# Turning h by accumulation in PSUM, with transposes, evictions and gates in halves

**Profiler page.** How to read it: one execution, slowest core, us unless ns; L and a number is a source line. 1 busy time by engine, 2 the same in 40 slices (tenths; PEclk the granted TensorE clock), 3 DMA queues, 4 the chain that set the end, 5 groups by cost and what they waited for, 6 DMA issues and landing times.

```text
span 406.9 us, 5376 instructions; the slowest of 8 cores (400.8 to 406.9 us)
## 1 busy us (share of the span) xinstructions
PE 333.1 (82%) x2192; PEld 145.8 (36%) x2192; DVE 150.0 (37%) x365; ACT 69.5 (17%) x127; POOL 90.2 (22%) x102
## 2 busy tenths in 40 slices
PE   7799999999999969999997799859618465566595
PEld 2688554556566323333322235423201000011121
DVE  0112776324453321101102238324799677500001
ACT  1031572024640310000011111321210000000000
POOL 0010006310100100000000000140375565666540
PEclk9999999999999987999996999997955655556689
DMA  7999999999985699999999999999499999999990
GB/s 189 303 338 344 217 306 332 337 342 337 341 305 193 213 283 300 304 348 341 345 343 348 343 352 324 329 292 356 122 298 325 329 309 334 318 352 308 319 351 33
DMA packets 22937, 123.16 MB, mean 303 GB/s; under 512 B 2688, under 2 KB 3200, under 8 KB 12800
## 3 DMA queue, kind: packets, MB, share of 16 engines
q1 hardware_dynamic: 13264, 88.53, 66.3%
q0 software_dynamic: 9216, 33.56, 25.3%
q10 hardware_dynamic: 432, 0.72, 0.8%
HBM read 122.54 MB, written 0.13 MB: 301 GB/s over the span
## 4 chain that ended last, share of the span: by engine, by line
PE 52%; DMA 19%; issue 10%; POOL 10%; DVE 6%; ACT 2%; SPq 1%; POOLq 0%; DVEq 0%
PE psum L387 21%; DMA ring<-in_stream 12%; POOL ring L1197 9%; DMA ring<-in_v,arena 6%; PE psum L429 5%; PE psum L473 5%; PE psum L394 3%; PE psum L485 2%; PE psum L403 1%; PE psum L548 1%; PE psum L539 1%; PE psum L382 1%; PE psum L614 1%; PE psum L630 1%; PE psum L591 1%
## 5 line engine op out<-in xcount | busy, mean ns | idle before, releaser
L394 PE MATMUL psum<-ring,arena 128*32 128x256 f32 x448 | 43.6, 474 | 24.6 <-DMA ring<-in_stream 8.7
L387 PE MATMUL psum<-ring,xT 128*64 128x512 f32 x256 | 61.1, 628 | 0.8 <-DVE xT L1426 0.8
L901 PE MATMUL psum<-arena 128*128 128x512 bf16 x64 | 31.2, 591 | 26.9 <-DVE ring L1621 13.7
L1621 DVE SCALAR_TENSOR_TENSOR ring<-ring,psum 128x1024 f32<-128x1024 f32 x32 | 38.6, 1220 | 8.6 <-DMA ring<-in_u,arena 7.1
L1197 POOL DMA_INDIRECT ring<-in_u,arena x32 | 32.5, 1015 | 34.3 <-issue 18.4
L387 PE MATMUL psum<-ring,arena 128*64 128x512 f32 x160 | 38.0, 596 | 0.0
L1197 POOL DMA_INDIRECT ring<-in_v,arena x32 | 32.1, 1004 | 19.8 <-issue 17.2
L429 PE MATMUL psum<-arena,ring 128*128 128x256 f32 x128 | 29.6, 385 | 3.8 <-DMA ring<-in_stream 2.1
L387 PEld LDWEIGHTS psum<-ring,xT 128*64 128x64 f32 x256 | 18.4, 144 | 36.8 <-issue 35.1
L394 PEld LDWEIGHTS psum<-ring,arena 128*32 128x32 f32 x448 | 11.7, 120 | 54.4 <-issue 21.5
L473 PE MATMUL psum<-ring,arena 128*128 128x512 f32 x64 | 29.7, 602 | 0.0
(11 more groups left out here) (341 smaller groups left out, 351.3 us busy)
## 6 DMA issues: line engine op xcount, KB each, us to landing
ring<-in_stream SPq DMA_DIRECT2D x78, 1024.0 KB, 28.6
arena<-in_x SPq DMA_DIRECT2D x1, 1024.0 KB, 16.5
arena<-in_keys SPq DMA_DIRECT2D x2, 512.0 KB, 34.8
consts<-in_consts SPq DMA_DIRECT2D x1, 985.5 KB, 21.3
arena<-in_xT SPq DMA_DIRECT2D x1, 768.0 KB, 10.1
rows<-in_rows SPq DMA_DIRECT2D x2, 384.0 KB, 30.5
ring<-in_stream ACTq DMA_DIRECT2D x1, 512.0 KB, 8.6
ring<-in_stream SPq DMA_DIRECT2D x1, 512.0 KB, 12.6
```

Of the source, the lines that this page charges most:

```text
L387: mm = mm_(bank[b][c * L:(c + 1) * L, :], lhsT, w[:, c * HALF:(c + 1) * HALF], start=first, stop=last)
L394: mm = mm_(bank[b][rs, 0:QUART], lhsT, w[:, q * QUART:(q + 1) * QUART], start=first, stop=last)
L901: mm = mm_(psum[n % 2][:, c * HALF:(c + 1) * HALF], part_sum[:, n % PAIRS, :], xparts[:, c * HALF:(c + 1) * HALF], start=True, stop=True)
L1621: V.scalar_tensor_tensor(row, row, 1.0, psum[n % 2][:, :], ALU.mult, ALU.mult, accum_out=dots[:, n:n + 1]).then_inc(S["dot_done"], 1)
```

**Timings so far.**

| | us |
|---|---|
| median of 3 runs | 409.85 (409.2 to 411.25) |
| profiled execution, own time | 408.72 |
| span of its slowest core, core 1 | 406.9 |
| spans of the eight cores | 400.8 to 406.9 |
| PE busy in the span | 333.1 (82%) |
| DVE busy | 150.0 (37%) |
| ACT busy | 69.5 (17%) |
| POOL busy | 90.2 (22%) |
| HBM read | 122.54 MB, 301 GB/s over the span |

**Computes.**

```python
mix_out = jnp.einsum('btc,cd->btd', mix, w_out[i])
h = h + rms_norm(mix_out, post_mix_norm[i])
u = jnp.einsum('btd,df->btf', rms_norm(h, pre_mlp_norm[i]), w_mlp_up[i])
y = jnp.einsum('btf,fd->btd', jnp.square(jax.nn.relu(u)), w_mlp_down[i])
h = h + rms_norm(y, post_mlp_norm[i])
e = rms_norm(jnp.einsum('bte,ed->btd', p[i], w_ple_proj[i]), ple_norm[i])
gate = jax.nn.sigmoid(jnp.einsum('btd,de->bte', h, w_ple_gate[i]))
h = h + e * gate
```

**Change tried.** The sum h + tmp*r is turned without being formed first: `turn_base` multiplies the old h with the identity into PSUM early, and `turn_rest` adds tmp times a diagonal matrix of the scales r. The turned halves go to banks 6 and 7 (6 and 5 for the mixer output) and are evicted one at a time; the next product starts on the first half. Squares, head sums, the gate and its product are in halves; ScalarE runs a one-column Silu ahead of the output. The means of squares are multiplied some tiles later, and `keep_warm` (products with zeros) has fewer repeats in three places.

```diff
+        diag_r = gsig.rearrange("p h n -> p (h n)")[:, 0:P]
...
-            keep_warm(2, 5)
-
-            n_tr = [0]
-
-            def transposed(b, src):
-                transposes(b, src, S["tr_full"])
-                n_tr[0] += 1
-                pe.wait_ge(S["xT_out"], n_tr[0])
-
-            pe.wait_ge(S["mix_done"], 1)
-            transposes(6, mixed, S["tr_full"])
-            n_tr[0] += 1
-            keep_warm(4, 5)
-            pe.wait_ge(S["xT_out"], n_tr[0])
+            keep_warm(2, 1)
+
+            def half_done(half, turn):
+                pe.wait_ge(S["xT_out"], 2 * turn + half + 1)
+
+            def turned(turn, k):
+                if k % 4 % 2 == 0 and k < 4:
+                    half_done(k // 2, turn)
+                return kview(xT, k)
+
+            for half, b in enumerate((6, 5)):
+                pe.wait_ge(S["turn_in"], half + 1)
+                for j in range(2):
+                    mm = nc.tensor.transpose(bank[b][:, j * P:(j + 1) * P], tr_rows(mixed, 2 * half + j), ident)
+                mm.then_inc(S["tr_full"], 1)
+            keep_warm(1, 1)
+
+            def turn_base():
+
+                for j in range(4):
+                    mm_(bank[6 + j // 2][:, j % 2 * P:(j % 2 + 1) * P], tr_rows(h, j), ident, start=j % 2 == 0, stop=False)
+
+            def turn_rest(half, by):
+                for j in range(2):
+                    mm = mm_(bank[6 + half][:, j * P:(j + 1) * P], tr_rows(tmp, 2 * half + j), by, start=False, stop=j == 1)
+                mm.then_inc(S["tr_full"], 1)
+
             for k in range(KD):
-                rows_tile(4, tile(G_OUT + k), kview(xT, k), k == 0, k == KD - 1).then_inc(tiles_done, 1)
+                rows_tile(4, tile(G_OUT + k), turned(0, k), k == 0, k == KD - 1).then_inc(tiles_done, 1)
                 if k == 1:
                     pair_mean(N_EMB)
+            pe.wait_ge(S["side_in"], 128)
+            pe.wait_ge(S["turn_in"], 3)
+            turn_base()
             pair_mean(N_MIXED)
-            pe.wait_ge(S["h_done"], 1)
-            transposed(6, h[:, :])
-            pair_mean(N_PRE_MLP)
+            pe.wait_ge(S["turn_in"], 4)
+            for half in range(2):
+                turn_rest(half, diag_r)
 
             def mid_transposes(r):
                 pe.wait_ge(S["mid_done"], r + 1)
@@ -760,7 +773,10 @@
 
                     pe.wait_ge(S["mid_done"], r - 1)
                 for k in range(KD):
-                    rows_tile(4 + r % 2, tile(g_mlp("up", r) + k), kview(xT, k), k == 0, k == KD - 1).then_inc(tiles_done, 1)
+                    rows_tile(4 + r % 2, tile(g_mlp("up", r) + k), kview(xT, k) if r else turned(1, k), k == 0, k == KD - 1)\
+                        .then_inc(tiles_done, 1)
+                    if r == 0 and k == 2:
+                        pair_mean(N_PRE_MLP)
                     if r and k == KD // 2:
                         mid_transposes(r - 1)
 
@@ -775,18 +791,27 @@
 
             for kind, r in MLP_ORDER:
                 (up if kind == "up" else down)(r)
+            pe.wait_ge(S["midT_out"], MLP_ROUNDS)
+            pe.wait_ge(S["h_done"], 1)
+            turn_base()
             pair_mean(N_MLP)
-
-            pe.wait_ge(S["h_done"], 2)
-            transposed(6, h[:, :])
-            rows_product(4, G_GATE, xT)
-            pe.wait_ge(S["h_done"], 3)
-            transposed(6, h[:, :])
-            pair_mean(N_MIX2)
-
-            rows_product(5, G_GAGG, xT)
+            pe.wait_ge(S["turn_in"], 5)
+            for half in range(2):
+                turn_rest(half, diag_r)
+            for k in range(KD):
+                rows_tile(4, tile(G_GATE + k), turned(2, k), k == 0, k == KD - 1).then_inc(tiles_done, 1)
+            pe.wait_ge(S["turn_in"], 6)
+            turn_base()
+            for half in range(2):
+                pe.wait_ge(S["turn_in"], 7 + half)
+                turn_rest(half, ident)
+            for k in range(KD):
+                rows_tile(5, tile(G_GAGG + k), turned(3, k), k == 0, k == KD - 1).then_inc(tiles_done, 1)
+                if k == 2:
+                    pair_mean(N_MIX2)
...
-            keep_warm(10, 1)
+            keep_warm(6, 1)
...
+            A(silu_seen, eps, ACT.Silu)
             act.wait_ge(S["o_full"], 1)
-            A(mixed, bank[0], ACT.Square).then_inc(S["head_sq"], 1)
+            for o in (slice(0, T), slice(T, HALF)):
+                A(mixed[:, o], bank[0][:, o], ACT.Square).then_inc(S["head_sq"], 1)
...
-            A(tmp, bank[4], ACT.Sigmoid).then_inc(S["gate_out"], 1)
+            for o in (slice(0, T), slice(T, HALF)):
+                A(tmp[:, o], bank[4][:, o], ACT.Sigmoid).then_inc(S["gate_out"], 1)
...
-            dve.wait_ge(S["head_sq"], 1)
-            link(V.tensor_reduce(hsum, heads4(mixed), axis=AX_X, op=ALU.add))
+            for half in range(2):
+                heads = slice(2 * half, 2 * half + 2)
+                dve.wait_ge(S["head_sq"], half + 1)
+                ins = V.tensor_reduce(hsum[:, heads], heads4(mixed)[:, heads, :], axis=AX_X, op=ALU.add)
+            link(ins)
             dve.wait_ge(S["head_scales"], 2)
             V.scalar_tensor_tensor(hsum, hsum, 1.0 / P, row_eps, ALU.mult, ALU.add).then_inc(S["hsum_done"], 1)
             dve.wait_ge(S["zg_out"], 1)
             link(V.tensor_tensor(mtmp, bank[0], gate, ALU.mult))
             dve.wait_ge(S["head_scales"], 3)
-            V.tensor_tensor(heads4(mixed), heads4(mtmp), spread(hr, P), ALU.mult).then_inc(S["mix_done"], 1)
-            n_tr = [0]
-
-            def xT_out(b, gain=None):
-                n_tr[0] += 1
-                dve.wait_ge(S["tr_full"], n_tr[0])
-                src = bank[b].rearrange("p (j c t) -> p j c t", j=4, c=2)
-                if gain is None:
-                    V.tensor_copy(xT[:, :, :, :], src).then_inc(S["xT_out"], 1)
-                else:
-                    g = col(gain, 0, KD).rearrange("p (c j) -> p j c", c=2).unsqueeze(3).to_broadcast([P, 4, 2, L])
-                    V.tensor_tensor(xT[:, :, :, :], src, g, ALU.mult).then_inc(S["xT_out"], 1)
+            for half in range(2):
+                heads = slice(2 * half, 2 * half + 2)
+                V.tensor_tensor(heads4(mixed)[:, heads, :], heads4(mtmp)[:, heads, :], spread(hr[:, heads], P), ALU.mult).then_inc(S["turn_in"], 1)
...
+            def xT_out(turn, banks=(6, 7), gain=None):
+                for half, b in enumerate(banks):
+                    dve.wait_ge(S["tr_full"], 2 * turn + half + 1)
+                    src = bank[b][:, 0:T].rearrange("p (j c t) -> p j c t", j=2, c=2)
+                    o = xT[:, 2 * half:2 * half + 2, :, :]
+                    if gain is None:
+                        V.tensor_copy(o, src).then_inc(S["xT_out"], 1)
+                    else:
+                        g = col(gain, 0, KD).rearrange("p (c j) -> p j c", c=2)[:, 2 * half:2 * half + 2, :]
+                        V.tensor_tensor(o, src, g.unsqueeze(3).to_broadcast([P, 2, 2, L]), ALU.mult).then_inc(S["xT_out"], 1)
...
-                if scale is not None:
+                if scale is None:
+                    V.tensor_scalar(diag_r, ident, r, None, ALU.mult).then_inc(S["turn_in"], 1)
+                else:
+                    V.tensor_scalar(diag_r, ident, r, scale, ALU.mult, ALU.mult).then_inc(S["turn_in"], 1)
                     link(V.tensor_tensor(r, r, scale, ALU.mult))
                 V.scalar_tensor_tensor(h[:, :], tmp, r, h[:, :], ALU.mult, ALU.add).then_inc(S["h_done"], 1)
...
-            xT_out(6, "head_norm")
+            xT_out(0, (6, 5), "head_norm")
...
-            xT_out(6)
+            xT_out(2)
 
             dve.wait_ge(S["h_done"], 2)
-            link(V.tensor_tensor(h[:, :], h[:, :], halo[:, :], ALU.add))
-            dve.wait_ge(S["gate_out"], 1)
-            link(V.tensor_tensor(tmp, tmp, emb, ALU.mult))
+            V.tensor_tensor(h[:, :], h[:, :], halo[:, :], ALU.add).then_inc(S["turn_in"], 1)
+            for half, o in enumerate((slice(0, T), slice(T, HALF))):
+                dve.wait_ge(S["gate_out"], half + 1)
+                V.tensor_tensor(tmp[:, o], tmp[:, o], emb[:, o], ALU.mult).then_inc(S["turn_in"], 1)
+            xT_out(3, gain="mix2")
+            dve.wait_ge(S["turn_in"], 8)
             V.tensor_tensor(h[:, :], h[:, :], tmp, ALU.add).then_inc(S["h_done"], 1)
-
-            xT_out(6, "mix2")
```

More of the change, by code:

```diff
@@ L292, in build @@
         var_in, rs_cf, root_in, r_y = small(1), small(1), small(2), small(2)
-        r_mlp, r_mean = small(1), small(1)
+        r_mlp, r_mean, silu_seen = small(1), small(1), small(1)
         lnbeta = logs[:, 8:16]
@@ L301, in build @@
             kk_full lmat_done attA_out lm_ready t_full t_out d_full xy_done xinv_done q_gained ks_full
-            rhs_done vn_full vn_out st_full st_out o_full head_sq hsum_done zg_out mix_done tr_full
+            rhs_done vn_full vn_out st_full st_out o_full head_sq hsum_done zg_out turn_in tr_full
```

(26 more changed lines are left out.)

**Effect.** Change in run time: -0.62%.

The changed kernel took 407.1 us (median; 409.3 for the kernel before, measured beside it); the ratio is 0.9938, 95% interval 0.9919 to 0.9956, so about 2.5 us or 0.6% faster. The profiled execution of the changed kernel took 405.63 us, and its slowest core, now core 5, spans 403.6 us (396.8 to 403.6 over the cores). On the chips of the experiments part of the cores ran at a lower granted clock in nearly every execution of the kernels that keep the old turn ahead of the MLP without added zero products, and in a few of the others; the times leave those executions out, so there the kernel before has at most one time, and two of the experiments have none.

The account below looks back on a forecast made before the run. The prediction took the weight stream to set the pace from the gate product on, so only time while it stood for free slots counts: 1.6 us plus most of 1.1 us, 409.85 - 2.4 = 407.5 us, range 405.5 to 409.7.

Parts of the forecast that it names:

- the split of the stream's gain: Stream takes 1.6 us from the earlier output product and most of 1.1 us lost at the start of the MLP.
- The first term: Ahead of the output product: it starts about 1.6 us earlier, and the weight stream gains that 1.6 us.
- the second, 0.8 in the sum: Start of the MLP: the stream regains most of the 1.1 us lost there, counted as 0.8 us.
- the sum of 2.4 us: Whole kernel: the stream's gains at output product and MLP start together, about 2.4 us off 409.85 us.
- The feared other side: Output product: fewer fillers lower the clock, slots free slowly, identity products cost more, about 411.5 us; slower by over 0.5%: 0.06.

**Why the sum held and its terms did not.**

The main cause of the gain is that the weight stream no longer stands for want of free ring slots at the start of the MLP. Before, TensorE came out of the gap ahead of the MLP at half clock (0.69 on average in 147 to 152 us, 0.79 in 152 to 160), freed its first slots late, and the stream stood: DMA share 0.86 in 152 to 160 us, and only 314 GB/s in the 10 us behind. After, the clock is 1.00, the share 0.99 and the rate 341 GB/s (means of the cores). Between 134 and 170 us each core received 11.52 MB instead of 10.70; the 0.82 MB are 2.4 us at the stream's 343 GB/s, and the kernel became 2.5 us faster (0.9938, 0.9919 to 0.9956).

- That the stream sets the end behind the MLP, so that only what happens while it stands for slots counts: right. A delay of about 3.7 us, made by 18 products with zeros, showed no cost ahead of the gate product (405.1 us) and took the whole gain ahead of the output product (409.3 us, on a chip where the kernel before took 409.4 us in one execution).
- That the gaps before the gate product and the second block, forecast at 1.3 and 2.3 us shorter, turn into waiting for tiles: right in the main, with 1.2 and 1.7 us. TensorE's wait for tiles between 205 and 262 us rose from 1.0 to 6.7 us on the slowest core. With these two turns undone the kernel took 407.1 us, and its first gather of expert rows came 0.5 us later than in the changed kernel, which took 407.1 and 406.5 us on two other chips.
- That the output product starts 1.6 us earlier and the gap ahead of the MLP shrinks by 1.8: it was 1.4 and 1.2 us. TensorE's whole gain was forecast at 7 us and was about 9.5: the MLP became 1.9 us shorter and the gate product 2.0, because both now start at the full clock; on the one core of the changed kernel where the clock still fell there, the gate product took 8.8 us instead of 7.1. The forecast had left the clock out of its sum.
- The step that failed is the split of the stream's gain: "It takes the 1.6 us of the earlier output product and most of the 1.1 us lost at the start of the MLP." In the traces the stream's standing time between 134 and 147 us fell by 0.44 us only (1.60 to 1.16, mean of the cores). The start of the MLP gave 1.05 us of standing time (1.09 to 0.04 in 152 to 160 us) and about 0.8 us more by its rate in 160 to 170 us (27 GB/s over 10 us, at 343 GB/s). The forecast had taken the share of 1.00 behind the pause for the full rate, but on its core the rate there was 299 GB/s. The first term was too large by 1.2 us, the second, 0.8 in the sum, too small by 1.0; the sum of 2.4 us came out by luck, because the two errors cancel.
- Nor are the two terms separate. With the turn ahead of the MLP alone the kernel received 11.27 MB, and took 407.4 us against 406.5 for the whole change on that chip, with ranges that overlap; with the turn ahead of the output product alone four cores received 11.36 MB, and the pause was gone although the first MLP tiles still ran at half clock. There is no time for that one, so this rests on the bytes. Each alone gives 0.57 to 0.66 MB, both together 0.82. It is a race between the stream, using up the slots of the output product, and the first freed slots of the MLP: either lead wins it, and the second adds little.
- The feared other side, a falling clock by fewer zero products, went the other way: the clock rose to 1.00 ahead of the MLP, though there are fewer zero products in two places (1 instead of 4 behind the mixer's transposes, 6 instead of 10 later in the kernel; in the third place only the bank is another). Two things changed in that gap: the products of the old h with the identity stand in it, and it is 1.2 us shorter; which of them holds the clock was not tried apart. That the clock is the link, and not the length of the gap, was shown by the kernel before with 11 zero products put into the gap and nothing else: a gap of 4.9 us instead of 5.2, clock 1.00, share 0.99, 11.33 MB and 406.9 us, beside 406.5 for the whole change. So by the bytes about three quarters of the gain (0.63 MB of 0.82 to 0.85, the changed kernel having received 11.52 and 11.55 MB in two runs) needed none of the new turns.

What stays open is how much the last two turns, ahead of the gate product and the second block, give. Put into the kernel before alone they have no time to compare; the first gather of the cores that could be read was 0.4 to 0.8 us earlier, with no more bytes received. Undone in the changed kernel they left 407.1 us, on a chip where the changed kernel with a later gate product took 405.1 us, so up to 2 us is not excluded by the times.

The Silu table load (1.28 us) moved from the path behind the mixer output to 125.74 us, into idle time. The Trainium skill, page ScalarE: Activation LUTs, section What ACT_TABLE_LOAD costs, gives about 1283 ns for such a load; this case's traces agree, with 1.28 us in both kernels.

**What to carry to other kernels.**

Where a ring of buffers is fed by a stream that sets the end, ask at each gap of the consumer whether the ring is full or empty behind it: time saved while it is full counts, time saved later turns into waiting. Look at the clock of the first tiles behind the gap, since they free the first slots, and a few filler products in the gap can be worth much of what a shorter gap is: here 11 of them brought three quarters of the bytes. Effects that win the same race do not add: before adding two terms, ask whether either alone would end the stall.

**What the runs showed of the hardware.**

- Ahead of the MLP a gap of 4.9 us filled with 11 zero products kept the granted clock at 1.00 on all eight cores; one of about 5.2 us without them let it fall to 0.50 on all eight, and on core 1 before it stood there from 150 to 156 us, over the first MLP products.
- The DMA share did not show the whole loss: behind the pause it was back at 1.00 in 160 to 170 us while the rate stood at 314 GB/s (mean of the cores), against 341 GB/s at the same share where there had been no pause. Share and GB/s have to be read together.
